# Two transformer blocks on one core: the first block's query projections without the meta tokens, and the decay and rate products of the second block one tile later

## The chip, the cores and the metric

The kernel runs on one core of a Trainium2 chip. The metric is device time in microseconds (us) for one execution. Lines named L1036 and the like are lines of the kernel before. Engines: PE is TensorE, ACT is ScalarE, DVE is VectorE, POOL is GpSimd, SP is the engine that issues most transfers.

## The reference, cut to what matters

`x` is 256 tokens of 1024 features. The first block puts 16 meta tokens ahead of them (272 tokens of context, `CTX`), makes all projections from one normalised input, and runs a pooling mixer and two attentions of six heads each over the 272 tokens. Its output keeps only the 256 tokens of `x`:

```python
h = jnp.concatenate([meta, x, jnp.zeros(...)], axis=1)
a = rmsnorm(h, norm1[i])
proj = a @ w_in[i]
u, qf, kf, vf, fl, qs, ks_, vs = jnp.split(proj, IN_SPLITS, axis=-1)
...
return h[:, N_META:N_META + s_len]
```

So keys and values are needed for all 272 tokens, and the queries `qf` and `qs` for the 256 tokens alone. With one layer, no result of a meta token's query reaches the output.

The second block works on the 256 tokens. Its time mix makes a decay and a rate from two narrow projections:

```python
p = p + mu * (p_prev - p)
r, k, v, dw, da, dg = _split(p, RWKV_SIZES)
w_log = -jax.nn.softplus(-(w0 + jnp.tanh(dw) @ w2)) - 0.5
decay = jnp.exp(-jnp.exp(w_log))
a = jax.nn.sigmoid(a0 + da @ a2)
g = jax.nn.sigmoid(dg) @ g2
```

## The kernel before, in words

The program is written engine by engine, each with its own list of instructions in fixed order, and semaphores between them. Features lie on partitions, tokens along the free axis. Each fp32 weight tile (128 columns of output, 8 parts of 128 inputs, `KT` = 8) is split into a rounded part and a rest: ACT makes `w_hi` (`split_hi`, L1552), DVE makes `w_lo` (`split_lo`, L2037) and counts `w_split`. The activations are split in the same way (`act_hi`, `act_lo`). A tile is then 8 × 3 = 24 matmuls (`part_products`, L597 to L599). Four split tiles are kept (`SLOTS`), and weights come from memory in blocks of two tiles into a ring of two blocks (`RING`); SP may load a block once DVE has split the tiles of the block two before.

**First projections.** There are 21 tiles (`TILES1`) of 272 tokens. Tile t goes to bank t % 2 of the accumulation memory; DVE takes it out in `take_first` (L2075) and counts `proj1_copied`; PE waits for tile t - 2 to be taken before it makes tile t. The query tiles are `QS` = (2, 8, 14) and `QF` = (4, 10, 16). Attention work of three rounds stands between the tiles: `sb_logits`, `fox_scores`, `sb_sums`, `fox_turn` and others. All of them read queries as `META:CTX`. `sb_sums` (L802) needs what ACT and DVE make of the logits (`sb_logarithms`, L1594; `sb_rests`, L2101).

**Second projections.** There are 25 tiles (`TILES2`) of 256 tokens. Tile 0 (`WA0`) carries `dw` and `da`, tile 1 (`G0`) `dg`; both are made together, part by part, while their input is normalised. Tile 2 (`GL0`) is narrow and made by `narrow_products` (L616). Tile t goes to bank t % 2, tile 2 to bank 6 (`bank2`). Tiles 0 and 1 are shifted by a token: ACT scales them into `shift_buf` (L1864), DVE adds the rest (L2433) and counts `shifted`. ACT's order at the first tiles is: shift scale of tile 0, `w_hi` of tile 4, tanh of `dw` into `lora_w` (L1880, counts `lora_inputs`), shift scale of tile 1, `w_hi` of tile 5, sigmoid of `dg` (L1883), a copy of tile 2 (L1867, `branch_copied`), `w_hi` of tile 6, then, behind `lora_products`, eight sigmoids (L1888) that read what `decay_and_rate` has made, then the sigmoid of the folded tile 2 (L1871), which counts `proj2_plain`. DVE's order is: add for tile 0, `w_lo` of tile 4, add for tile 1, `w_lo` of tile 5.

`decay_and_rate` (L1036, L1037) multiplies `lora_w` and `da` with 128-column weights into banks 2 to 5. `gates` (L1044) stands ahead of tile 5 and waits for `proj2_plain` of tile 2. PE waits ahead of tile 3 for `shifted` of tile 1, since both use bank 1. In the middle of tile 3 stands the fold of tile 2 (L1153), which waits for `branch_copied`.

Of the kernel before, what the change touches and what calls it, by code (L numbers as in the profile page):

```python
# [22 lines left out]
KT = D // P  # L23
SEQ = 256
META = 16
CTX = META + SEQ
# [8 lines left out]

FL0, U0 = 0, 19
KS, QS, KF, QF, VS, VF = (tuple(range(n, U0, 6)) for n in range(1, 7))
TILES1 = 21
POOL_WINDOWS = (2, 4, 8, 16)

# [26 lines left out]
SLOTS = 4  # L67
# [4 lines left out]
def blocks_of(tiles):  # L72
    return -(-tiles // 2)
# [3 lines left out]
B_IN1 = 0  # L77
B_OUT1 = B_IN1 + blocks_of(TILES1)
B_UP1 = B_OUT1 + KT // 2
# [8 lines left out]
T_IN1 = 0  # L88
T_OUT1 = T_IN1 + TILES1
T_UP1 = T_OUT1 + KT  # L90
# [75 lines left out]
def normed(name, k):  # L166

    return FEEDING.index(name) * KT + k + 1
# [104 lines left out]
def build_program(nc, xT, weights, consts, vecs, out):  # L273
# [3 lines left out]
    def S(name):  # L277
        if name not in sems:
            sems[name] = ctx.enter_context(nc.semaphore(name))
        return sems[name]  # L280

    def sb(name, shape):
        return ctx.enter_context(nc.sbuf_tensor(name, shape, F32))
# [4 lines left out]
    with ctx:  # L288
# [7 lines left out]
        nrm = sb("nrm", [P, 2, CTX])  # L296
# [7 lines left out]
        act_hi, act_lo = acts[:, 0], acts[:, 1]  # L304
# [6 lines left out]
        ps = ctx.enter_context(nc.psum_tensor("ps", [P, 8, 512], F32))  # L311
# [45 lines left out]
        def carve(at, *shape, parts=P, mem=arena):  # L357
            n = int(np.prod(shape))
            names = " ".join("abcd"[:len(shape)])
            return mem[0:parts, at:at + n].rearrange(f"p ({names}) -> p {names}",  # L360
                                                       **dict(zip("abcd", shape))), at + n

        proj, at = carve(0, TILES1, CTX)
        vtok, at = carve(at, 3, 12, HD)
# [226 lines left out]
        def _(pe):  # L593
            def part_products(dst, slot, k, hi, lo, first, last):


                pe.matmul(dst, w_hi[:, slot, k, :], hi, start=first, stop=False, skip_group_check=True)  # L597
                pe.matmul(dst, w_hi[:, slot, k, :], lo, start=False, stop=False, skip_group_check=True)  # L598
                return pe.matmul(dst, w_lo[:, slot, k, :], hi, start=False, stop=last, skip_group_check=True)  # L599

            def tile_products(dst, slot, n, first=None, between=None):


                for k in range(KT):
                    if first is not None:
                        pe.wait_ge(S("normed"), normed(first, k))
                    mm = part_products(dst, slot, k, act_hi[:, k, 0:n], act_lo[:, k, 0:n], k == 0, k == KT - 1)
                    if between is not None and k < KT - 1:
                        between(k)
                return mm  # L610
# [263 lines left out]
            def sb_values(r):  # L874
                if r > 0:
                    pe.wait_ge(S("head_root"), r)
                weighted_values(r, *by_block(sb_pT), sb_pTm, 0, 0, "sb_out")
# [6 lines left out]
            def head_sums(r):  # L884

                pe.wait_ge(S("head_squares"), r + 1)
                pe.matmul(ps[:, 7, :], C("head_ones"), hsq[:, 2 * r:2 * r + 2, :].rearrange("p a b -> p (a b)"),
                          start=True, stop=True).then_inc(S("head_sums"), 1)

            for t in range(TILES1):  # L890
                r, at = (t - 1) // 6, (t - 1) % 6

                if at == 0 and r > 0:
                    sb_sums(r - 1)
                    if r > 1:
                        head_sums(r - 2)
                if at == 1 and r > 0:
                    turn_values(r - 1)
                if at == 2 and r > 0:
                    fox_turn(r - 1)  # L900
                    sb_values(r - 1)
                if at == 4 and r > 0:
                    fox_values(r - 1)

                def between(k):
                    if at == 3 and 0 <= r < 3 and k in (0, 2, 4):
                        sb_logits(r, k // 2)
                    if at == 5 and 0 <= r < 3 and k in (0, 1, 3, 4):
                        fox_scores(r, k // 3, k % 3)

                pe.wait_ge(S("w_split"), T_IN1 + t + 1)
                if t >= 2:
                    projected(t - 2)
                tile_products(ps[:, t % 2, 0:CTX], (T_IN1 + t) % SLOTS, CTX, "norm1" if t == 0 else None, between)\
                    .then_inc(S("proj1_ready"), 1)
                if t == 0:
                    first_sums(4, KT)
# [22 lines left out]
            sb_values(2)  # L940
            projected(TILES1 - 1)
            pe.wait_ge(S("normed"), normed("mixer1", 3))
# [6 lines left out]
            for t in range(2):  # L949
                mm = pe.matmul(ps[:, 4, t * SEQ:(t + 1) * SEQ], V("pool_w", t * P, P), pool_s[:, 0, t, META:CTX],  # L950
                               start=True, stop=True, skip_group_check=True)
# [23 lines left out]
            for at, k in enumerate((0, KT - 2, KT - 1)):  # L975
# [4 lines left out]
                mm = pe.matmul(ps[:, 3, 0:SEQ], C("ones"), sq_gained[:, k, :], start=(at == 0), stop=(at == 2))  # L980
            mm.then_inc(S("norm_sums"), 1)

            for at, k in enumerate((4, 5, 6, 7, 0)):
# [4 lines left out]
                mm = pe.matmul(ps[:, 2, 0:SEQ], C("ones"), sq_plain[:, k, :], start=(at == 0), stop=(at == 4))  # L988
# [120 lines left out]
            for k in range(KT):  # L1109
                pe.wait_ge(S("normed"), normed("norm4", k))  # L1110
                for t in range(2):
                    mm = part_products(ps[:, t, 0:SEQ], (T_IN2 + t) % SLOTS, k, act_hi[:, k, 0:SEQ],
                                       act_lo[:, k, 0:SEQ], k == 0, k == KT - 1)
# [1 line left out]
                        mm.then_inc(S("proj2_ready"), 1)  # L1115

            for t in range(2, TILES2):
                if t == 3:
                    decay_and_rate()
                if t == 5:  # L1120
                    pe.wait_ge(S("proj2_plain"), plain_upto(GL0))
                    gates()
                if t == 6:
                    pe.wait_ge(S("lora_sigmoids"), 1)
                    turn_values(VS1, True)
                if t == 12:
                    turn_values(VW1, False)
                if t == 14:
                    pe.wait_ge(S("values_kept"), 2)
                    pe.wait_ge(S("key_squares"), 2)  # L1130
                    sums_by_head(scr, 0, "key_sums")
                if t == 16:
                    pe.wait_ge(S("key_sums_kept"), 1)
                    pe.wait_ge(S("key_squares"), 4)
                    sums_by_head(scr, 1, "key_sums")
                if t % 2 and 0 <= (t - 7) // 2 < UNITS:
                    nsa_scores((t - 7) // 2)
                if t % 2 == 0 and 0 <= (t - 10) // 2 < UNITS:
                    nsa_turn((t - 10) // 2)
                if t % 2 and 0 <= (t - 11) // 2 < UNITS:  # L1140
                    nsa_values((t - 11) // 2)
                pe.wait_ge(S("w_split"), T_IN2 + t + 1)

                if t > 2 and is_shifted(t - 2):
                    pe.wait_ge(S("shifted"), shifted_upto(t - 2))
                elif t > 4:
                    pe.wait_ge(S("proj2_plain"), plain_upto(t - 2))

                def between(k):
                    if t == GL0 + 1 and k == 3:  # L1150

                        pe.wait_ge(S("branch_copied"), 1)
                        pe.matmul(ps[0:32, bank2(GL0), SEQ:2 * SEQ], C("fold32"), proj2[:, GL0, :], start=True,  # L1153
                                  stop=True, skip_group_check=True).then_inc(S("branch_folded"), 1)

                if t == GL0:
                    mm = narrow_products(ps[:, bank2(t), 0:SEQ])
                else:
                    mm = tile_products(ps[:, bank2(t), 0:SEQ], (T_IN2 + t) % SLOTS, SEQ, None, between)
                mm.then_inc(S("proj2_ready"), 1)  # L1160
# [348 lines left out]
            for at, k in enumerate((0, KT - 2, KT - 1)):  # L1509
                if k == 0:  # L1510
                    pe.wait_ge(S("squares_gathered"), KT - 3)
                else:
                    pe.wait_ge(S("norm_squares"), (nth("norm6") - 1) * KT + k + 1)
                mm = pe.matmul(ps[:, norm_bank("norm6"), 0:SEQ], C("ones"), sq[:, k, 0:SEQ], start=(at == 0),
                               stop=(at == 2))
# [4 lines left out]
        def _(act):  # L1520
# [135 lines left out]

            for t in range(TILES1):
                split_hi(T_IN1 + t + SLOTS)
# [371 lines left out]
        def _(dve):  # L2030
# [39 lines left out]
            def take_first(t):  # L2070

                dve.wait_ge(S("proj1_ready"), t + 1)
                n = 6 if t == FL0 else P
                scale = HD ** -0.5 if t in QS + QF else 1.0
                dve.scalar_tensor_tensor(proj[0:n, t, :], ps[0:n, t % 2, 0:CTX], scale, nrm[0:n, 1, 0:CTX],  # L2075
                                         ALU.mult, ALU.mult).then_inc(S("proj1_copied"), 1)


# [350 lines left out]
            for t in range(TILES2):  # L2429
                if is_shifted(t):  # L2430
                    k = shifted_upto(t) - 1
# [390 lines left out]
```

## Time and profile before

| | us |
|---|---|
| median of 3 runs | 721.71 |
| lowest and highest of them | 720.74, 725.04 |
| the profiled execution | 720.93 |
| its span | 718.9 |
| PE busy, of the span | 696.6 |
| DVE busy | 522.8 |
| ACT busy | 416.4 |
| mean granted clock of TensorE | 0.996 |

Busy time is the union of the records of an engine. Matmul records overlap: a matmul is shown with its whole passage through the array, so the pace of a row of matmuls is read from start to start, not from the length of one. A bracket behind a record gives the idle time of the engine ahead of it and who ended it. The span is some 2 us less than the time of the execution.

### The profile page before, as it was taken

How to read it: one execution, taken by the hardware profiler on the slowest of the kernel's cores; microseconds unless marked ns; L12 is line 12 of the kernel's file. 1: busy time of each engine (PE TensorE's matmuls, PEld its weight loads, DVE VectorE, ACT ScalarE, POOL GpSimd, SP SyncE). 2: the span in 40 equal slices, each digit the busy share in tenths (PEclk: the TensorE clock that was granted, in tenths of full speed). 3: DMA queues.
4: the chain of work that ended last, by engine and by line, in shares of the span. 5: the costliest groups of instructions: out<-in, count | busy, mean ns of one | idle time of the engine just before them, and what ended most of it. 6: DMA issues, size and time to landing. Idle time of an engine off the chain costs nothing.

```text
span 718.9 us, 15450 instructions
## 1 busy us (share of the span) xinstructions
PE 696.6 (97%) x6106; PEld 606.0 (84%) x6106; DVE 522.8 (73%) x957; ACT 416.4 (58%) x738; POOL 15.8 (2%) x23
## 2 busy tenths in 40 slices
PE   6999999999999999998999999998999999999996
PEld 5877778988888888888898888787988888888885
DVE  4574647678989996447677896776678999985456
ACT  5565555575756665436887765444575666665332
POOL 0000000020000000000100000000110000000000
PEclk9999999999999999999999999999999999999999
DMA  6542322536665555552443351411335555545531
GB/s 228 209 143 78 118 96 81 173 122 234 250 216 210 204 204 176 185 199 92 170 175 119 118 176 67 172 62 61 118 131 196 201 198 206 180 175 193 210 124 58
DMA packets 16735, 113.73 MB, mean 158 GB/s; under 512 B 2000, under 2 KB 2128, under 8 KB 3632
## 3 DMA queue, kind: packets, MB, share of 16 engines
q1 hardware_dynamic: 15984, 109.22, 42.8%
q0 software_dynamic: 704, 3.85, 1.6%
q8 instruction: 35, 0.57, 0.3%
q14 instruction: 12, 0.10, 0.0%
HBM read 112.01 MB, written 1.05 MB: 157 GB/s over the span
## 4 chain that ended last, share of the span: by engine, by line
PE 85%; DVE 6%; ACT 4%; issue 2%; DMA 2%; DVEq 0%; SPq 0%; ACTq 0%
PE ps L622 22%; PE ps L624 11%; PE ps L684 9%; PE ps L597 8%; PE ps L599 7%; PE ps L598 7%; PE ps L686 5%; PE ps L1019 2%; PE ps L1006 2%; ACT w_hi L1552 1%; DVE w_lo L2037 1%; DMA ring<-in_weights 1%; PE ps L1087 1%; DMA vec<-in_vecs 1%; DVE acts L2239 1%
## 5 line engine op out<-in xcount | busy, mean ns | idle before, releaser
L2037 DVE TENSOR_TENSOR w_lo<-ring,w_hi 128x1024 fp32r<-128x1024 f32 x193 | 235.4, 1221 | 97.6 <-ACT w_hi L1552 96.3
L1552 ACT ACTIVATE w_hi<-ring 128x1024 fp32r<-128x1024 f32 x193 | 203.3, 1055 | 114.9 <-PE ps L686 51.5
L622 PE MATMUL ps<-acts,w_hi 128*128 128x512 f32 x704 | 246.6, 393 | 0.8 <-ACT act_in L1705 0.7
L624 PE MATMUL ps<-acts,w_lo 128*128 128x256 f32 x704 | 197.4, 280 | 0.0
L622 PEld LDWEIGHTS ps<-acts,w_hi 128*128 128x128 f32 x704 | 132.2, 188 | 31.6 <-DVE acts L2239 1.9
L597 PE MATMUL ps<-acts,w_hi 128*128 128x256 f32 (+1 forms) x456 | 136.3, 299 | 1.8 <-DVE acts L2622 0.7
L624 PEld LDWEIGHTS ps<-acts,w_lo 128*128 128x128 f32 x704 | 132.3, 188 | 0.1
L599 PE MATMUL ps<-acts,w_lo 128*128 128x256 f32 (+1 forms) x456 | 129.5, 284 | 0.0
L598 PE MATMUL ps<-acts,w_hi 128*128 128x256 f32 (+1 forms) x456 | 129.2, 283 | 0.0
L597 PEld LDWEIGHTS ps<-acts,w_hi 128*128 128x128 f32 x456 | 85.8, 188 | 13.2 <-issue 9.1
L684 PE MATMUL ps<-hid,w_hi 128*128 (+1 forms) x272 | 94.4, 391 | 0.0
L598 PEld LDWEIGHTS ps<-acts,w_hi 128*128 128x128 f32 x456 | 86.0, 189 | 0.8 <-issue 0.7
L599 PEld LDWEIGHTS ps<-acts,w_lo 128*128 128x128 f32 x456 | 86.0, 189 | 0.0
L686 PE MATMUL ps<-hid,w_lo 128*128 (+1 forms) x272 | 76.2, 280 | 0.0
L684 PEld LDWEIGHTS ps<-hid,w_hi 128*128 128x128 f32 x272 | 50.9, 187 | 11.2
L686 PEld LDWEIGHTS ps<-hid,w_lo 128*128 128x128 f32 x272 | 51.4, 189 | 0.0
L1756 ACT ACTIVATE hid<-f 128x256 f32 (+1 forms) x44 | 18.4, 419 | 32.4 <-DVE f L2288 32.4
L2075 DVE SCALAR_TENSOR_TENSOR arena<-ps,nrm 128x272 f32<-128x272 f32 (+1 forms) x21 | 9.1, 435 | 27.2 <-PE ps L599 26.8
L1749 ACT ACTIVATE yT<-ps 128x256 f32<-128x256 f32 x44 | 16.6, 377 | 20.7 <-PE ps L624 20.7
L1744 ACT ACTIVATE yT<-ps 128x256 f32<-128x256 f32 x44 | 16.7, 378 | 16.4 <-PE ps L624 16.3
L2270 DVE TENSOR_TENSOR yT<-ps,yT 128x256 f32<-128x256 f32 x44 | 18.5, 420 | 7.1 <-ACT yT L1744 7.1
L1747 ACT ACTIVATE f<-yT 128x256 f32<-128x256 f32 x44 | 18.4, 417 | 6.1 <-DVE yT L2273 5.2
(389 smaller groups left out, 937.2 us busy)
## 6 DMA issues: line engine op xcount, KB each, us to landing
ring<-in_weights SPq DMA_DIRECT2D x101, 1024.0 KB, 4.8
res<-in_xT SPq DMA_DIRECT2D x2, 544.0 KB, 4.2
ring<-in_weights SPq DMA_DIRECT2D x2, 512.0 KB, 5.8
cst<-in_consts POOLq DMA_DIRECT2D x1, 1024.0 KB, 5.1
out_features<-yT SPq DMA_DIRECT2D x4, 256.0 KB, 2.2
cst<-in_consts POOLq DMA_DIRECT2D x1, 945.5 KB, 4.8
vec<-in_vecs POOLq DMA_DIRECT2D x1, 677.0 KB, 4.2
cst<-in_consts POOLq DMA_DIRECT2D x1, 656.0 KB, 9.9
```

The costliest lines, as they stand in the source:

```text
L597: pe.matmul(dst, w_hi[:, slot, k, :], hi, start=first, stop=False, skip_group_check=True)
L598: pe.matmul(dst, w_hi[:, slot, k, :], lo, start=False, stop=False, skip_group_check=True)
L599: return pe.matmul(dst, w_lo[:, slot, k, :], hi, start=False, stop=last, skip_group_check=True)
L622: pe.matmul(ps[:, bank, :].rearrange("p (x t) -> p x t", x=2), w_hi[:, slot, k, :], acts[:, :, at, 0:SEQ], start=(k == 0), stop=(k == KT - ...
L624: return pe.matmul(ps[:, bank, 0:SEQ], w_lo[:, slot, k, :], act_hi[:, at, 0:SEQ], start=False, stop=(k == KT - 1), skip_group_check=True)
L684: pe.matmul(ps[:, down_bank(f), :].rearrange("p (x t) -> p x t", x=2), w_hi[:, t % SLOTS, f, :], both, start=(d == 0), stop=False, skip_gr ...
L686: mm = pe.matmul(ps[:, down_bank(f), 0:SEQ], w_lo[:, t % SLOTS, f, :], hi, start=False, stop=False, skip_group_check=True)
L1552: act.activation(w_hi[:, t % SLOTS].rearrange("p k c -> p (k c)"), ring[:, b % RING, half].rearrange("p k c -> p (k c)"), ACT.Copy)\
L1747: act.activation(sig[:, m, :], gated[:, m, :], ACT.Sigmoid).then_inc(S("sigmoid"), 1)
L1756: act.activation(dst, sig2[:, m, :], ACT.Copy).then_inc(S("hid_rounded"), 1)
L2037: dve.tensor_tensor(w_lo[:, t % SLOTS].rearrange("p k c -> p (k c)"), ring[:, b % RING, half].rearrange("p k c -> p (k c)"), w_hi[:, t % S ...
L2270: dve.tensor_tensor(gated[:, m, :], ps[:, 2 * m, 0:SEQ], cross[:, m, 0, :], ALU.add)\
```

## The change

The query tiles of the first projections are made and taken out for tokens 16 to 271 alone (`first_token`). `decay_and_rate` moves on PE from ahead of tile 3 to ahead of tile 4 of the second projections. No instruction is added and none is left out.

```diff
+def first_token(t):
+    return META if t in QS + QF else 0
...
-            def tile_products(dst, slot, n, first=None, between=None):
+            def tile_products(dst, slot, n, first=None, between=None, c0=0):
...
-                    mm = part_products(dst, slot, k, act_hi[:, k, 0:n], act_lo[:, k, 0:n], k == 0, k == KT - 1)
+                    mm = part_products(dst, slot, k, act_hi[:, k, c0:n], act_lo[:, k, c0:n], k == 0, k == KT - 1)
...
-                tile_products(ps[:, t % 2, 0:CTX], (T_IN1 + t) % SLOTS, CTX, "norm1" if t == 0 else None, between)\
+
+                c0 = first_token(t)
+                tile_products(ps[:, t % 2, c0:CTX], (T_IN1 + t) % SLOTS, CTX, "norm1" if t == 0 else None, between, c0)\
                     .then_inc(S("proj1_ready"), 1)
...
             for t in range(2, TILES2):
-                if t == 3:
+                if t == 4:
                     decay_and_rate()
...
-                dve.scalar_tensor_tensor(proj[0:n, t, :], ps[0:n, t % 2, 0:CTX], scale, nrm[0:n, 1, 0:CTX],
+                ts = slice(first_token(t), CTX)
+                dve.scalar_tensor_tensor(proj[0:n, t, ts], ps[0:n, t % 2, ts], scale, nrm[0:n, 1, ts],
                                          ALU.mult, ALU.mult).then_inc(S("proj1_copied"), 1)
```

PE's instructions from tile 2 to tile 4 of the second projections, before (L616 makes tile 2, L1036 and L1037 are `decay_and_rate`, L597 to L599 the tiles, L1153 the fold; "waits" names semaphores):

```order
L616 MATMUL ps<-act_in,f 32x256 [waits w_split]
L616 MATMUL ps<-act_in,f 32x256 x7
L1036 MATMUL ps<-scratch,vec 128x256 [waits lora_inputs]
L1037 MATMUL ps<-arena,vec 128x256
...
L597 MATMUL ps<-acts,w_hi 128x256 [waits shifted,w_split]
L598 MATMUL ps<-acts,w_hi 128x256
L599 MATMUL ps<-acts,w_lo 128x256
...
L1153 MATMUL ps<-arena,cst 32x256 [waits branch_copied]
```

The same place in the changed kernel, whose lines have moved by 6 to 8 (L622 is the old L616, L1044 and L1045 are `decay_and_rate`):

```order
L622 MATMUL ps<-act_in,f 32x256 [waits w_split]
L622 MATMUL ps<-act_in,f 32x256 x7
L603 MATMUL ps<-acts,w_hi 128x256 [waits shifted,w_split]
L604 MATMUL ps<-acts,w_hi 128x256
L605 MATMUL ps<-acts,w_lo 128x256
...
L1161 MATMUL ps<-arena,cst 32x256 [waits branch_copied]
...
L1044 MATMUL ps<-scratch,vec 128x256 [waits lora_inputs]
L1045 MATMUL ps<-arena,vec 128x256
...
L603 MATMUL ps<-acts,w_hi 128x256 [waits w_split]
```

Tile 3, with its wait for `shifted`, now stands directly behind the narrow tile 2, and the eight decay and rate matmuls stand behind tile 3. On ACT and DVE nothing moves here.

## Rows read from the trace of the kernel before

**Rows 1.** The page: busy us, share of the span, instructions.
```profile
PE 696.6 (97%) x6106; PEld 606.0 (84%) x6106; DVE 522.8 (73%) x957; ACT 416.4 (58%) x738; POOL 15.8 (2%) x23
```

**Rows 2.** Timeline of PE, second and last matmul of tile 7 (start us, us, what).
```profile
48.48 0.29 PE L598 MATMUL ps<-acts,w_hi 128*128 128x272 f32 x1
51.24 0.29 PE L599 MATMUL ps<-acts,w_lo 128*128 128x272 f32 x1
```

**Rows 3.** Timeline of PE, second and last of 24 matmuls of 256 columns.
```profile
122.59 0.28 PE L598 MATMUL ps<-gap,w_hi 128*128 128x256 f32 x1
125.22 0.28 PE L599 MATMUL ps<-gap,w_lo 128*128 128x256 f32 x1
```

**Rows 4.** Chain of waits through the first round (start us, us, what).
```profile
19.64 1.14 DVE w_lo L2037
...
20.80 7.81 DMA ring<-in_weights
...
40.95 0.60 DVE hid L2101
```

**Rows 5.** Timeline of PE, the first `sb_sums`; in brackets idle us and releaser.
```profile
41.69 0.47 PE L802 MATMUL ps<-gap 128*128 128x512 f32 x1 [0.39 <-DVE hid L2101]
```

**Rows 6.** Stretches: us, busy us (instructions) of PE, PEld, DVE, ACT, POOL, granted clock, DMA share, GB/s.
```profile
44.60:120.00 75.40, 75.40 (x516) 59.48 (x516) 41.19 (x73) 43.69 (x80) 0.00 (x0) 1.00 0.31 110
```

**Rows 7.** Timeline of PE, tiles 2 to 5 of the second projections.
```profile
347.53 1.07 PE L616 MATMUL ps<-act_in,f 128*32 128x256 f32 x16
349.33 0.48 PE L1036 MATMUL ps<-scratch,vec 64*128 64x256 f32 x1 [0.72 <-ACT scratch L1880]
...
350.94 0.38 PE L1036 MATMUL ps<-scratch,vec 64*128 64x256 f32 x1
...
351.25 0.38 PE L597 MATMUL ps<-acts,w_hi 128*128 128x256 f32 x1
...
354.94 0.28 PE L597 MATMUL ps<-acts,w_hi 128*128 128x256 f32 x1
...
357.78 1.89 PE L1044 MATMUL ps<-scratch,vec 128*128 128x256 f32 x8
359.32 0.47 PE L597 MATMUL ps<-acts,w_hi 128*128 128x256 f32 x1
```

**Rows 8.** Timeline of ACT, same place.
```profile
348.87 0.40 ACT L1880 ACTIVATE scratch<-arena 64x256 f32<-64x256 f32 x1
349.18 0.46 ACT L1864 ACTIVATE arena<-ps,vec 128x256 f32<-128x256 f32 x1
...
353.06 1.06 ACT L1552 ACTIVATE w_hi<-ring 128x1024 fp32r<-128x1024 f32 x1 [1.71 <-DMA ring<-in_weights]
354.02 1.55 ACT L1888 ACTIVATE f<-ps,vec 128x256 f32<-128x256 f32 x4
...
356.88 0.36 ACT L1871 ACTIVATE arena<-ps 24x256 f32<-24x256 f32 x1
...
362.54 0.38 ACT L1873 ACTIVATE arena<-ps 128x256 f32<-128x256 f32 x1 [0.51 <-PE ps L599]
```

**Rows 9.** Timeline of DVE, same place.
```profile
349.00 1.23 DVE L2037 TENSOR_TENSOR w_lo<-ring,w_hi 128x1024 fp32r<-128x1024 f32 x1 [0.35 <-ACT w_hi L1552]
350.14 0.48 DVE L2433 SCALAR_TENSOR_TENSOR arena<-ps,cst,arena 128x256 f32<-128x256 f32 x1
```

**Rows 10.** Timeline of PE, its two idle times between tile 5 and the last tile.
```profile
376.87 0.88 PE L1087 MATMUL ps<-cst,arena 128*128 128x128 f32 x6 [0.26 <-DVE arena L2412]
420.29 0.88 PE L1087 MATMUL ps<-cst,arena 128*128 128x128 f32 x6 [0.41 <-DVE arena L2412]
```

**Rows 11.** Stretches for the clock, columns as in rows 6.
```profile
474.50:477.90 3.40, 3.40 (x98) 3.18 (x98) 2.05 (x3) 1.62 (x3) 0.00 (x0) 1.00 0.88 296
477.90:481.30 3.40, 3.02 (x90) 2.84 (x82) 1.38 (x5) 1.50 (x3) 0.00 (x0) 0.50 0.05 17
334.60:338.00 3.40, 2.21 (x13) 1.43 (x12) 2.92 (x9) 3.32 (x10) 0.00 (x0) 1.00 0.00 0
```

## The prediction

> **What bounds the kernel now.** I read the page first: PE is busy 696.6 of 718.9 us [rows 1], so nearly every microsecond that PE spends or waits is in the time, and what ACT, DVE or the transfers do counts only where PE waits for them. Next I read the two places that the change touches.
>
> In the first projections the question is where PE is truly the bound. From 44.6 to 120.0 us it is busy 75.40 of 75.40 [rows 6]: there a shorter tile shortens the time. Ahead of 41.69 it is not. PE idles 0.39 us at the first `sb_sums` and is released by DVE [rows 5], and the chain of waits behind that release goes from DVE's L2101 back over a weight transfer of 7.81 us to DVE's split at 19.64 [rows 4], past query tiles 2 and 4 without touching them.
>
> In the second projections I read PE, ACT and DVE side by side around tile 3. PE ends the narrow tile 2 at 347.53 + 1.07 = 348.60, idles 0.72 us until ACT's tanh (348.87 + 0.40 = 349.27) and starts `decay_and_rate` at 349.33 [rows 7, 8]. That idle time is what a later place for the block could remove. But tile 3 has a wait of its own: `shifted` of tile 1. ACT scales that tile from 349.18 to 349.64, DVE is then still at a split until 349.00 + 1.23 = 350.23 and does the shift at 350.14 to 350.62 (records overlap a little) [rows 8, 9]. Before the change nothing shows of this wait, as PE is in `decay_and_rate` until tile 3 starts at 351.25.
>
> **Query tiles of 256 columns.** Between the second and the last matmul of a tile lie 22 paces. With 272 columns they take 51.24 - 48.48 = 2.76 us, 125.5 ns each [rows 2]; with 256 columns 125.22 - 122.59 = 2.63 us, 119.5 ns each [rows 3]. The change saves 6.0 ns on 24 × 6 = 144 matmuls, 0.86 us of PE. Tiles 2 and 4 lie ahead of the wait at 41.69: their 0.29 us goes into that wait, which becomes about 0.7 us. Left are tiles 8, 10, 14 and 16: 96 × 6.0 ns = **0.58 us saved**. Bounds: nothing, should operands that begin at column 16 cost as much as the columns save (rows for that operand of a tile do not exist), and 0.86 us, should the first two tiles count as well. DVE's six copies of 256 instead of 272 columns are hidden in any case: PE does not wait for a copy there [rows 6].
>
> The rows show 6.0 ns for 16 columns. The Trainium skill ("TensorE: Matmul & The Clock Gate", section "Wait — 56ns, not 53.3ns?") gives a warm matmul as N ÷ 2.4 GHz plus about 2.5 ns. By that 16 columns would be 6.7 ns and the four tiles 0.64 us, an estimate from that page; its 109 ns for 256 columns does not agree with this trace's 119.5, so the rows decide.
>
> **`decay_and_rate` a tile later.** Step by step, with the distances from start to start of [rows 7]: `decay_and_rate` to tile 3 is 1.92 us, tile 3 to tile 4 is 3.69, tile 4 to `gates` 2.84, `gates` to tile 5 1.54.
>
> 1. Tile 3 no longer waits for the tanh, but for the shift, which nothing in the change makes earlier (ACT and DVE there hang on their own earlier work). With the 0.06 us from release to start that rows 7 and 8 show for the tanh, it starts at 350.62 + 0.06 = 350.68, 0.57 us earlier than 351.25. PE idles 350.68 - 348.60 = 2.08 us in place of 0.72: the wait is **replaced by one 1.36 us longer**.
> 2. `decay_and_rate`, which issues matmuls alone and no transfer, then starts at 350.68 + 3.69 = 354.37, its inputs long ready, and tile 4 at 356.29 where it was 354.94: +1.35 us.
> 3. Behind this waits ACT. Its last product ended at about 350.94 + 0.38 = 351.32, 1.99 us after the first began; now at 356.36. ACT's eight sigmoids L1888, which began at 354.02 behind `w_hi` of tile 6 (that wait for a transfer hid the products before) [rows 8], begin at 356.40, 2.38 us later. Queued behind them on ACT are L1871 and the splits of tiles 7 and 8. L1871 ends at 356.88 + 0.36 + 2.38 = 359.62.
> 4. PE ends tile 4 at 356.29 + 2.84 = 359.13, but `gates` needs L1871: it starts at 359.68, a new wait of 0.55 us. Against 357.78 that is **+1.90 us**, and tile 5 starts at 361.22.
> 5. ACT had 0.51 us to spare ahead of the copy of tile 5 [rows 8]: its delay of 2.38 shrinks to 1.9 us there, level with PE's. DVE's splits and its scan follow ACT and have some microseconds until PE asks for tile 7 or 8. The transfer for tiles 10 and 11 waits on DVE's split of tile 7 and moves with it. So nothing beyond 1.90 is added, and up to the last tile PE idles only twice, 0.26 and 0.41 us, both for work that itself hangs on PE's earlier tiles [rows 10], so nothing is given back.
>
> Bounds for this part: +1.35 us, if `gates` is not held, and +2.38 us, if ACT's whole delay reaches PE. I take 1.90, the middle step, since each of its waits has a row.
>
> **Sum:** -0.58 + 1.90 = +1.3 us. On the profiled execution (720.93) that is 722.2; it lies 0.8 us under the median of the runs shown (721.71), on which the sum would be 723.0. I forecast **722.5 us**. A measurement of this kernel tells about 1% (7.2 us) from no change, so this is "same" on any of these readings. The forecast's own range is 721.4 (720.93 - 0.86 + 1.35) to 724.1 (721.71 + 2.38).
>
> **Rivals.**
>
> *The wait is really gone, and the kernel is faster.* Were the shift of tile 1 over when PE ends tile 2, tile 3 would follow at once, and `decay_and_rate` would find its inputs ready: -0.72 us there, and L1888 would start near its old time. With -0.58 that gives 720.93 - 1.3 = 719.6. What decides is the end of DVE's shift: with it before about 349.3 us tile 4 starts no later than before, after that later. The trace has 350.62, with a full split of 1.23 us ahead of it on DVE [rows 9]. For it speaks only that such orders between ACT and DVE can move by a fraction of a us in another execution. Chance 0.12.
>
> *Given back later.* The 1.9 us are swallowed by the waits of [rows 10] and by slack in the recurrence behind the projections; then the first part alone is left: 720.3. Against it: the waits between are 0.67 us together, and hang on PE. Chance 0.10.
>
> *The clock falls.* The longer idle time brings TensorE to its lower level. The trace has one such stretch in mid-kernel: from 477.9 to 481.3 the granted clock was 0.50 (1.2 GHz of 2.4), behind 3.4 us full of small matmuls, while around the 1.19 us of idle time near 336 it stayed at 1.00 [rows 11]. Like that one, a stretch of 3.4 us at half speed would cost at most 1.7 us more: 720.93 + 1.3 + 1.7 = 723.9. The idle time of 2.08 us would be the longest on PE between its start and its end, directly behind the narrow tile, so no row excludes a fall there. Chance 0.10. The Trainium skill ("TensorE: Matmul & The Clock Gate", section "What's actually happening") says that half speed is the default and that only recent activity of the array keeps the full clock; by that rule this rival's mechanism is the change's own doing.
>
> *The narrower tiles bring nothing* (the change's first part does not do what it says, as the pace is set by something other than columns): +1.9 alone, 722.8. Chance 0.05.
>
> The forecast keeps 0.63. All cases lie within 1%. The three runs shown spread over 4.3 us by themselves, which widens the range upward and is most of what could carry it over a bound. **Range 719.8 to 725.2 us.** Faster by over 1%: 0.02; within 1%: 0.95; slower by over 1%: 0.03.
>
> **What the profile after would show.** Tiles 2, 4, 8, 10, 14 and 16 at 256 columns with some 119.5 ns from start to start; PE's idle time at the first `sb_sums` near 0.7 us; no idle time ahead of `decay_and_rate`, but about 2.1 us ahead of tile 3, released by DVE's shift, and about 0.5 us ahead of `gates`, released by ACT; sigmoids L1888 directly behind the products; the distance from the narrow tile to tile 5 longer by 1.9 us; clock 1.00 throughout that place. The prediction is wrong if tile 3 starts before 349.3 us on that scale, if `gates` is not held, or if the idle times further on shrink.

## The result, and the profile after

| | before | changed | ratio (95% interval) |
|---|---|---|---|
| median of 12 runs each, us | 721.36 | 723.72 | 1.0028 (1.0017 to 1.0038) |
| the same kernels in a later comparison, 35 and 12 runs | 721.54 | 722.69 | 1.0021 (1.0009 to 1.0033) |
| profiled execution: span, us | 718.9 | 721.5 | |

The change costs 1.5 to 2 us by the ratios (1.2 and 2.4 us by the medians; the ratios are not the quotients of the medians), a quarter of a per cent: within 1%, and clear of the noise. The page after, which answers to [rows 1]:

```profile
PE 695.2 (96%) x6106; PEld 604.2 (84%) x6106; DVE 524.0 (73%) x957; ACT 417.1 (58%) x738; POOL 15.7 (2%) x23
```

PE has 1.4 us less to do in a span that is 2.6 us longer. Both of the change's places show. First, the query tiles; timeline of PE, the second and the last matmul of tile 8 (start us, us, what), for [rows 2, 3]:

```profile
48.91 0.29 PE L604 MATMUL ps<-acts,w_hi 128*128 128x256 f32 x1
51.51 0.28 PE L605 MATMUL ps<-acts,w_lo 128*128 128x256 f32 x1
```

22 paces in 2.60 us are 118.2 ns each, against 125.5 with 272 columns. The wait ahead of the first `sb_sums` ([rows 5]) grew from 0.39 to 0.53 us, and the first gate matmul stands behind:

```profile
42.12 0.47 PE L808 MATMUL ps<-gap 128*128 128x512 f32 x1 [0.53 <-DVE hid L2110]
150.91 0.51 PE L628 MATMUL ps<-acts,w_hi 128*128 128x512 f32 x1 [0.38 <-ACT act_in L1713]
```

From the one to the other it is 108.79 us, where before it was 151.26 - 41.69 = 109.57: **0.78 us saved**. Second, the start of the second projections on PE, for [rows 7]:

```profile
347.40 1.07 PE L622 MATMUL ps<-act_in,f 128*32 128x256 f32 x16
350.65 0.35 PE L603 MATMUL ps<-acts,w_hi 128*128 128x256 f32 x1 [2.18 <-DVE arena L2442]
354.39 0.48 PE L1044 MATMUL ps<-scratch,vec 64*128 64x256 f32 x1
356.32 0.39 PE L603 MATMUL ps<-acts,w_hi 128*128 128x256 f32 x1
359.72 1.99 PE L1052 MATMUL ps<-scratch,vec 128*128 128x256 f32 x8 [0.31 <-ACT arena L1879]
361.36 0.47 PE L603 MATMUL ps<-acts,w_hi 128*128 128x256 f32 x1
```

The idle time of 0.72 us ahead of `decay_and_rate` is gone. In its place PE idles 2.18 us ahead of tile 3, released by DVE's shift (L2442, the old L2433), and 0.31 ahead of `gates`, released by ACT's fold sigmoid. Let D be the distance from the start of the narrow tile 2 to the start of tile 5. It was 359.32 - 347.53 = 11.79 us and is 361.36 - 347.40 = 13.96: **2.17 us lost**. ACT and DVE at that place, for [rows 8, 9]:

```profile
352.92 1.06 ACT L1560 ACTIVATE w_hi<-ring 128x1024 fp32r<-128x1024 f32 x1 [1.70 <-DMA ring<-in_weights]
356.44 1.57 ACT L1896 ACTIVATE f<-ps,vec 128x256 f32<-128x256 f32 x4 [2.46 <-PE ps L1045]
...
359.31 0.36 ACT L1879 ACTIVATE arena<-ps 24x256 f32<-24x256 f32 x1
...
364.59 0.38 ACT L1881 ACTIVATE arena<-ps 128x256 f32<-128x256 f32 x1 [0.29 <-PE ps L605]
```

```profile
348.88 1.23 DVE L2045 TENSOR_TENSOR w_lo<-ring,w_hi 128x1024 fp32r<-128x1024 f32 x1 [0.36 <-ACT w_hi L1560]
350.02 0.48 DVE L2442 SCALAR_TENSOR_TENSOR arena<-ps,cst,arena 128x256 f32<-128x256 f32 x1
```

DVE's shift ends at 350.50 behind a full split, and PE starts 0.15 us later. ACT now waits 2.46 us for the decay products (L1044, L1045), where before their wait was hidden behind a transfer. It has caught up by the copy of tile 5, ahead of which it idles 0.29 us. Further on nothing changes up to 422 us; the two idle times of [rows 10] stand at the same size, 2.05 us later than before:

```profile
378.92 0.88 PE L1095 MATMUL ps<-cst,arena 128*128 128x128 f32 x6 [0.26 <-DVE arena L2421]
422.34 0.88 PE L1095 MATMUL ps<-cst,arena 128*128 128x128 f32 x6 [0.41 <-DVE arena L2421]
```

### The profile page after: what moved, and what is told of

Read it like the earlier page. It is cut to its first block, busy times and chain, and to the rows that moved or that the text cites. A ratio compares the mean times of both kernels' runs of the same rounds, so it can differ in the third digit from the quotient of the medians.

```text
span 721.5 us, 15450 instructions
## 1 busy us (share of the span) xinstructions
PE 695.2 (96%) x6106; PEld 604.2 (84%) x6106; DVE 524.0 (73%) x957; ACT 417.1 (58%) x738; POOL 15.7 (2%) x23
## 4 chain that ended last, share of the span: by engine, by line
PE 80%; DVE 8%; ACT 6%; DMA 3%; issue 3%; DVEq 0%; SPq 0%; ACTq 0%
PE ps L628 20%; PE ps L630 10%; PE ps L690 9%; PE ps L603 7%; PE ps L605 6%; PE ps L604 6%; PE ps L692 4%; PE ps L1027 2%; DMA ring<-in_weights 2%; DVE w_lo L2045 2%; ACT w_hi L1560 2%; PE ps L1014 1%; PE ps L1095 1%; DMA vec<-in_vecs 1%; DVE acts L2248 1%
## 5 line engine op out<-in xcount | busy, mean ns | idle before, releaser
L2084 DVE SCALAR_TENSOR_TENSOR arena<-ps,nrm 128x272 f32<-128x272 f32 (+2 forms) x21 | 9.0, 431 | 28.4 <-PE ps L605 26.7
```

## The experiments

Times are compared with the kernel before on the same chip. `decay_only`, `query_only`, `after_bank7` and `after_fold_first` share one set of its runs (median 721.08); `after_again` (the changed kernel once more, the 1.0021 of the table), `after_filled`, `early_queries` and `best` share another (721.54). D is read from each trace.

| kernel | ratio (95% interval) | D, us | longest idle of PE in D |
|---|---|---|---|
| before | | 11.79 | 0.72, tanh |
| changed, two traces | 1.0028, 1.0021 | 13.96, 13.96 | 2.18, shift |
| decay_only | 1.0045 (1.0026 to 1.0065) | 15.46 | 2.17, shift |
| query_only | 0.9993 (0.9983 to 1.0002) | 11.77 | 0.71, tanh |
| after_bank7 | 1.0006 (0.9988 to 1.0023) | 13.23 | 1.17, copy of tile 2 |
| after_fold_first | 1.0025 (1.0010 to 1.0039) | 14.88 | 2.17, shift |
| after_filled | 1.0012 (1.0002 to 1.0021) | 13.87 | 0.30, fold sigmoid |
| early_queries | 1.0002 (0.9991 to 1.0013) | 11.77 | 0.71, tanh |
| best | 0.9971 (0.9961 to 0.9981) | 11.18 | none shown |

**The two parts apart.** `decay_only`:

```diff
-                if t == 3:
+                if t == 4:
                     decay_and_rate()
```

> The kernel before with one edit: decay_and_rate ahead of tile 4 instead of tile 3. D is the distance from the start of the narrow tile 2 to the start of tile 5 on PE: 11.79 us before, 13.96 us after the change. Theory (PE is held by the shift of tile 1, then by ACT ahead of gates): D 13.9 to 14.1, PE idle 2.1 to 2.2 us ahead of tile 3, time +1.9 to +2.7 us against before, ratio about 1.003. Rival (the loss comes from elsewhere, the query tiles included): D near 12 and a ratio of 1.000 to 1.001.

Measured: 724.83 against 721.08 us, +3.75 where +1.9 to +2.7 was expected. `query_only` is the changed kernel with that line back at `t == 3`.

> The kernel before with the query tiles of 256 columns alone. Theory (only the four query tiles behind 41.7 us count): from the first sb_sums to the last matmul of the first projections 0.6 to 0.8 us less than before, the wait at the first sb_sums longer, time -0.3 to -0.8 us, ratio 0.9990 to 0.9996. Rival 1 (all six count): -0.9 to -1.1. Rival 2 (nothing gained): 1.000 and no shorter distance.

Measured: 720.65 against 721.08 us; the interval takes in no difference, but the trace has the distance (columns as before):

```profile
41.61 0.47 PE L808 MATMUL ps<-gap 128*128 128x512 f32 x1 [0.53 <-DVE hid L2110]
150.39 0.50 PE L628 MATMUL ps<-acts,w_hi 128*128 128x512 f32 x1 [0.37 <-ACT act_in L1713]
```

108.78 us, again 0.79 less than before. So the loss is the moved block's and the query tiles pay a third of it back. But `decay_only` lost more than the theory gave, and its trace tells why. Timeline of PE, then the stretches at that place (columns as in [rows 6]; granted clock behind the busy times):

```profile
347.39 1.07 PE L616 MATMUL ps<-act_in,f 128*32 128x256 f32 x16
350.62 0.36 PE L597 MATMUL ps<-acts,w_hi 128*128 128x256 f32 x1 [2.17 <-DVE arena L2433]
355.87 0.48 PE L1036 MATMUL ps<-scratch,vec 64*128 64x256 f32 x1
...
362.85 0.47 PE L597 MATMUL ps<-acts,w_hi 128*128 128x256 f32 x1
```

```profile
351.10:354.50 3.40, 3.40 (x14) 2.37 (x14) 1.09 (x2) 1.16 (x2) 0.00 (x0) 0.51 0.76 282
354.50:358.00 3.50, 3.50 (x29) 2.90 (x29) 0.73 (x1) 0.09 (x1) 0.00 (x0) 1.00 0.38 159
```

Directly behind the idle time the granted clock is 0.51 for 3.4 us (the lower level of 1.2 GHz), and PE does 14 matmuls there where the next stretch has 29. Tile 3 takes 355.87 - 350.62 = 5.25 us to `decay_and_rate`, against 354.39 - 350.65 = 3.74 after the change: 1.5 us more. That was my rival of the falling clock.

**Does the shift of tile 1 set the start of tile 3?** `after_bank7` gives tile 3 a bank of its own:

```diff
-    return 6 if t == 2 else t % 2
+    return {2: 6, 3: 7}.get(t, t % 2)
...
-                    pe.wait_ge(S("proj2_plain"), plain_upto(GL0))
+                    pe.wait_ge(S("proj2_plain"), plain_upto(3))
                     gates()
...
+                if t == 5:
+                    pe.wait_ge(S("shifted"), 2)
-                if t > 2 and is_shifted(t - 2):
+                if t > 3 and is_shifted(t - 2):
```

> The changed kernel, with tile 3 of the second projections in bank 7 instead of bank 1, so that it need not wait for the shift of tile 1 (gates, which use bank 7, now wait until tile 3 is copied). Theory (the wait for the shift is what the move of decay_and_rate laid bare): the 2.18 us of idle time ahead of tile 3 shrink below 0.3, gates are then held by ACT for about 0.9 us, D (13.96 after, 11.79 before) is 12.2 to 12.5, time 1.5 to 1.8 us under the changed kernel, ratio to before 0.999 to 1.0005. Rival (ACT's late sigmoids alone set D, wherever tile 3 starts): D stays at 13.5 or more.

Measured: 721.85 against 721.08 us. Timeline of PE:

```profile
346.16 1.07 PE L622 MATMUL ps<-act_in,f 128*32 128x256 f32 x16
347.16 0.38 PE L603 MATMUL ps<-acts,w_hi 128*128 128x256 f32 x1
350.01 0.62 PE L1163 MATMUL ps<-arena,cst 128*32 128x256 f32 x2 [1.17 <-ACT arena L1877]
357.75 1.99 PE L1052 MATMUL ps<-scratch,vec 128*128 128x256 f32 x8 [0.56 <-ACT arena L1883]
359.39 0.47 PE L603 MATMUL ps<-acts,w_hi 128*128 128x256 f32 x1
```

Tile 3 follows the narrow tile without any wait, so the bank was what held it. D is 13.23 and not the 12.2 to 12.5 that I expected: I had not looked at the fold inside tile 3, which waits for ACT's copy of tile 2, and about half of the idle time that was taken away came back as that wait of 1.17 us. The wait ahead of `gates`, which in bank 7 need the copy of tile 3 (L1883) too, also grew, from 0.31 to 0.56 us.

**Does ACT's order hold `gates`?** `after_fold_first` moves the fold's sigmoid ahead of the eight sigmoids:

```diff
                 if t == 2:
+                    act.wait_ge(S("branch_folded"), 1)
+                    act.activation(proj2[0:24, GL0, :], ps[0:24, bank2(GL0), SEQ:2 * SEQ], ACT.Sigmoid)\
+                        .then_inc(S("proj2_plain"), 1)
                     act.wait_ge(S("lora_products"), 1)
```

> The changed kernel, with ACT's sigmoid of the folded tile 2 (which gates wait for) ahead of the eight sigmoids behind lora_products. Theory (gates are held 0.3 to 0.55 us by that order): no idle time ahead of gates, D 13.4 to 13.6 instead of 13.96, ratio to before 1.001 to 1.0025. Rival (tile 5 then waits for the copy of tile 3, which stands behind the eight sigmoids): D stays at 13.9.

Its trace has half clock behind the idle time of 2.17 us as well, so D as a whole (14.88, expected 13.4 to 13.6) tells nothing:

```profile
351.20:354.60 3.40, 3.40 (x15) 2.37 (x14) 1.19 (x1) 1.32 (x2) 0.00 (x0) 0.53 0.85 289
```

The part behind `decay_and_rate` does:

```profile
355.23 0.48 PE L1044 MATMUL ps<-scratch,vec 64*128 64x256 f32 x1
357.16 0.38 PE L603 MATMUL ps<-acts,w_hi 128*128 128x256 f32 x1
360.11 1.89 PE L1052 MATMUL ps<-scratch,vec 128*128 128x256 f32 x8
361.65 0.47 PE L603 MATMUL ps<-acts,w_hi 128*128 128x256 f32 x1
```

From `decay_and_rate` to tile 5 it is 6.42 us, against 361.36 - 354.39 = 6.97 in the changed kernel, and no wait stands ahead of `gates`: 0.55 us less, the size of the fourth step. The rival's wait for the copy of tile 3 did not come.

**Is it the idle time that brings the clock down?** `after_again` is the changed kernel once more; `after_filled` puts useless work into the idle time, which shortens no wait:

```diff
+                if t == 3:
+                    for k in range(KT - 1):
+                        for x in range(2):
+                            pe.matmul(ps[:, 7, 0:SEQ], w_hi[:, (T_IN2 + t) % SLOTS, k, :], act_hi[:, k, 0:SEQ],
+                                      start=True, stop=True, skip_group_check=True)
```

> The changed kernel once more, unaltered. The traces of two kernels with the long idle time ahead of tile 3 (the one with decay_and_rate moved alone, and the one with the fold's sigmoid first) show a stretch of 3.4 us at half clock directly behind it, the trace of the changed kernel does not. Theory (the idle time brings the clock down in some executions and not in others): the trace here shows either, with 3.7 us from tile 3 to decay_and_rate at full clock or 5.2 us at half, and the times scatter over 4 us or more, ratio to before 1.002 to 1.004. Rival (the other kernels' half clock has a cause of their own): never here, and times as narrow as those of before, 720.1 to 722.

> The changed kernel, with 14 matmuls of tile 3's weights into the idle bank 7, whose result nobody reads, in the idle time ahead of tile 3. They take 14 x 0.12 = 1.7 of the 2.18 us and shorten no wait. Theory (the clock falls because PE idles there): no half clock between 345 and 365 us in the trace, the distance D from the narrow tile to tile 5 stays at 14.0, the median is 0.5 to 1.2 us under that of the changed kernel in the same call, and no run lies 4 us over before. Rival (the fall is chance, or comes from the kind of work there): half clock as often and the same median.

Neither trace has the half clock there, so no profile of the changed kernel itself shows it, and the trace of `after_again` decides nothing between its theory and its rival (its runs went from 721.69 to 725.47 us, wider than the rival's 720.1 to 722). Taken over all ten traces, half clock stands between 345 and 365 us in two of the four with this idle time and in none of the six without it.

What else can be compared are the runs, since each comes with its mean clock. In the changed kernel's 24 runs (two comparisons) 9 had a mean clock of 0.995 or less and took 724.3 us on average; the other 15 took 722.6. With `decay_only` and `after_fold_first`, which have the same idle time, it is 18 of 43 runs. In the kernels without it, `after_filled` left out, it is 16 of 110. With `after_filled` it is 1 of 12, and no run took more than 723.94 us, where the changed kernel reached 725.47 in the same comparison. Its idle time is filled while D stays long:

```profile
348.64 1.92 PE L1154 MATMUL ps<-acts,w_hi 128*128 128x256 f32 x14
350.77 0.39 PE L603 MATMUL ps<-acts,w_hi 128*128 128x256 f32 x1 [0.21 <-DVE arena L2447]
```

Its median (722.59) is only 0.1 us under that of `after_again` (722.69), against my 0.5 to 1.2, and the intervals of the two ratios (1.0012, 1.0021) overlap. So it is shown that half clock followed this idle time in two traces and cost 1.5 us there. The counts of runs support that filling the time prevents it; the medians do not settle it. A run's mean clock does not say where the clock was low. The trace of `after_bank7` has a mean clock of 0.994 and full clock around tile 3; its half clock lies near 480 us (columns as above):

```profile
480.00:484.00 4.00, 3.25 (x107) 3.25 (x110) 1.92 (x5) 0.85 (x2) 0.00 (x0) 0.50 0.01 4
```

Before itself has low runs, 9 of 35 in the later comparison, and they took 722.3 us on average where its other 26 took 721.2. So a low mean clock goes with a longer run without this idle time too.

**The query tiles ahead of the first wait.** `early_queries` is `query_only` with `first_token` giving 16 for tiles 2 and 4 alone.

> The kernel before with only the query tiles 2 and 4, the two ahead of the first sb_sums, at 256 columns. Theory (they stand in front of a wait that does not hang on them): the wait ahead of the first sb_sums is 0.1 to 0.3 us longer than the 0.39 of before, nothing behind it changes (109.6 us from there to the first matmul at 151), ratio 1.000. Rival (all six tiles count): -0.3 us, ratio 0.9996, with no longer wait there.

```profile
42.04 0.47 PE L808 MATMUL ps<-gap 128*128 128x512 f32 x1 [0.52 <-DVE hid L2110]
151.63 0.51 PE L628 MATMUL ps<-acts,w_hi 128*128 128x512 f32 x1 [0.38 <-ACT act_in L1713]
```

The wait is 0.13 us longer than before, from there to the gates it is 109.59 us (before 109.57), the ratio 1.0002. The place itself moves by 1.7 us from trace to trace (41.07 to 42.73 in ten traces), since it hangs on transfers; so 0.29 us could not be seen in the time. As a witness the longer wait is weak: in the eight traces with narrow tiles 2 and 4 it is 0.17 to 0.54 us, and 0.38 in `after_fold_first`, no longer than before's. And it is not always there. In `decay_only`, whose code is before's up to this place, DVE ended 1.64 us earlier than in before, and PE came to `sb_sums` last, with no idle time shown:

```profile
39.23 0.67 DVE L2101 TENSOR_TENSOR hid<-scratch,gap 16x512 fp32r<-16x512 f32 x1
41.07 0.40 PE L802 MATMUL ps<-gap 128*128 128x512 f32 x1
```

In such an execution the narrower tiles 2 and 4 would count. That they do not holds for nine of the ten traces, not as a rule.

**A version without the waits.** `best` joins what the others taught: query tiles of 256 columns, bank 7 for tile 3, `decay_and_rate` inside tile 3, and ACT's fold sigmoid and copy of tile 3 ahead of the eight sigmoids. The edits for bank 7 are those of `after_bank7` and are left out here; the eight sigmoids move with their wait.

```diff
-                if t == 4:
-                    decay_and_rate()
...
                 def between(k):
+                    if t == GL0 + 1 and k == 1:
+                        decay_and_rate()
...
                     act.activation(proj2[:, t, :], ps[:, bank2(t), 0:SEQ], ACT.Copy,
                                    scale=HD ** -0.5 if Q0 <= t < Q0 + 4 else 1.0).then_inc(S("proj2_plain"), 1)
+                if t == 3:
+                    act.wait_ge(S("lora_products"), 1)
...
                 if t + SLOTS < TILES2:
                     split_hi(T_IN2 + t + SLOTS)
...
-                if t == 2:
-                    act.wait_ge(S("lora_products"), 1)
```

> Query tiles as in the change; tile 3 of the second projections in bank 7; decay_and_rate inside tile 3, behind its second part, when the tanh is just done; ACT does the fold's sigmoid and the copy of tile 3 ahead of the eight sigmoids. Theory (each of PE's waits named has its cause removed): no idle time over 0.3 us between the narrow tile and tile 5, D 11.0 to 11.5 (11.79 before, 13.96 after), no half clock there, with the query tiles' 0.6 to 0.8 us a time 1.0 to 1.5 us under before, ratio 0.998 to 0.999. Rival (ACT's order gives the delay back further on, ahead of tiles 7 to 9): D as said, but idle time of PE or a longer distance between tile 5 and 420 us, ratio 0.9995 or more.

Measured: 719.38 us against 721.54, ratio 0.9971 (0.9961 to 0.9981), **2.1 us faster than before** and better than I expected. Timeline of PE:

```profile
346.38 1.07 PE L622 MATMUL ps<-act_in,f 128*32 128x256 f32 x16
347.38 0.38 PE L603 MATMUL ps<-acts,w_hi 128*128 128x256 f32 x1
348.28 0.48 PE L1044 MATMUL ps<-scratch,vec 64*128 64x256 f32 x1
350.21 0.39 PE L603 MATMUL ps<-acts,w_hi 128*128 128x256 f32 x1
...
356.02 1.89 PE L1052 MATMUL ps<-scratch,vec 128*128 128x256 f32 x8
357.56 0.47 PE L603 MATMUL ps<-acts,w_hi 128*128 128x256 f32 x1
```

PE goes from the narrow tile to tile 5 without an idle time, D is 11.18. 0.61 us from here and 0.8 from the query tiles make 1.4 us; the other 0.7 of the 2.1 us I cannot place, and the interval (1.4 to 2.8 us) takes the sum in. In the two traces 0.60 us of the difference lies ahead of the first `sb_sums` (41.09 against 41.69), a place that moves by more than that by itself. The clock may be a part as well: none of `best`'s 12 runs had a mean clock of 0.995 or less, and against before's 26 runs above that its mean is 1.7 us less (719.54 against 721.20). ACT gives nothing back further on: from tile 5 to the first idle time of [rows 10] it is 17.55 us in `best` (375.11 - 357.56) as in before (376.87 - 359.32).

## Why the prediction was right, point by point

The forecast, +1.3 us with 722.5 as the likeliest time, had the sign, the mechanism and the range. The measured time is 723.72 us, the change +2.0 us (1.2 to 2.7) in the first comparison and +1.5 (0.6 to 2.4) in the second.

- *What bounds the kernel.* Right: at both places PE's own distances set the time, and ahead of the first `sb_sums` they do not in nine of ten traces; in the trace of `decay_only` they do.
- *Query tiles.* The choice of four tiles out of six fits the traces, with the exception just named; the wait ahead of the first `sb_sums` grew to 0.53 us and not to the 0.7 forecast. The size was 0.58, measured 0.78: a tile of 24 matmuls gains 7.3 ns a matmul rather than 6.0, and tiles with attention work in between gain a little more (tile 10, with the fp32 logits inside, takes 0.21 us less). The pace that I took for 256 columns was that of the output projection, 119.5 ns; the query tiles themselves run at 118.2.
- *Steps 1 and 2, the wait replaced by a longer one.* Right, confirmed by taking the shared bank away. Idle time 2.18 where 2.08 was forecast. From the start of the narrow tile (0.13 us earlier in this trace) it is 3.25 us to tile 3 where the sum had 3.15, and 6.99 to `decay_and_rate` where it had 6.84. The release by DVE took 0.15 us, not 0.06.
- *Steps 3 and 4, ACT's sigmoids late and `gates` held.* Right. L1896 (the old L1888) started 9.04 us behind the start of the narrow tile, forecast 8.87. The idle time ahead of `gates` shows as 0.31 and not 0.55, but tile 4 to `gates` took the forecast 3.4 us, and with ACT's order changed the place was 0.55 us shorter.
- *Step 5, level again at tile 5, and nothing given back.* Right up to 422 us in its form: tile 5 starts +2.17 and not +1.90 later, and the same two idle times as in [rows 10] follow. Of the 0.27 us, 0.10 lies ahead of tile 3 and 0.10 between `gates` and tile 5 (1.64 us where 1.54 was taken).
- *The sum.* At these two places the trace gives -0.78 + 2.17 = +1.4, forecast +1.3. That it fits so closely is luck in part: the tiles saved 0.20 us more and the moved block cost 0.27 us more than forecast. That only about 1% can be told from no change was too cautious: the intervals here reach 0.1% to either side, and +1.5 to +2.0 us stands clear of no change.
- *The rival of the clock.* Its chance of 0.10 was too low for the kernels with this idle time: half clock stood behind it in two of their four traces, and cost 1.5 us where at most 1.7 was forecast. It comes in some executions and is not an alternative for all of them, as my rival had put it. The runs of the second comparison can be set side by side: with a mean clock above 0.995 the changed kernel took 722.5 us and before 721.2, 1.3 us apart, the forecast's sum; at 0.995 or less 724.0 and 722.3, 1.7 us apart. So the clock can have raised the measured change, but how much of it is the clock's at this place stays open: before has low runs of its own, and the changed kernel's two traces, with no half clock anywhere in mid-kernel, took 723.56 and 724.21 us. The Trainium skill ("TensorE: Matmul & The Clock Gate", section "What's actually happening") says that half speed is the default and that recent activity keeps the full clock. The two falls behind the idle time agree with that; by itself it does not tell why two other traces with the same idle time kept 1.00, nor why the clock fell in before's trace behind 3.4 us in which PE was busy throughout [rows 11].
- *The faster rival* failed for the reason given: DVE's shift stands behind a split. *Given back later* did not occur.

The profiled execution's span is 2.6 us longer, not 1.4. The rest lies outside the change's places: 0.43 us in the start that hangs on transfers (42.12 against 41.69), 0.2 in an idle time ahead of the matmul at 178.78 (0.48 in `decay_only`, whose code is before's up to there, so not the change's doing), and 0.6 behind 422 us, told below.

## What to carry to other kernels

Before moving a block out of a wait, ask what the next block waits for when the moved one no longer covers it: here tile 3's wait for its bank had been invisible behind `decay_and_rate`. Read each engine's queue at that place, waits inside the next block too (the fold in tile 3 cost me about half of the idle time won in `after_bank7`); removing one wait bared another, and only with all of them removed was the place shorter than before (11.18 against 11.79 us). An idle time on TensorE of some 2 us can cost more than itself, in some executions, by the slower clock behind it (1.5 us in two of four traces here). And a wait that one trace shows need not be there in the next: read more than one before you say that work ahead of it is free.

## What the runs showed of the hardware that I had not expected

In the stretch of small matmuls around 480 us the clock of the array mattered little. In before's trace the clock is at half there [rows 11], in the trace after it is not:

```profile
479.90:483.30 3.40, 1.93 (x96) 1.80 (x92) 1.34 (x5) 1.40 (x3) 0.00 (x0) 1.00 0.03 7
```

The same place, PE, before and then after (first column start):

```profile
480.63 1.04 PE L1006 MATMUL ps<-scratch,yT 64*64 64x64 f32 x17 [0.38 <-issue]
```

```profile
482.68 0.73 PE L1014 MATMUL ps<-scratch,yT 64*64 64x64 f32 x17 [1.47 <-issue]
```

It comes 2.05 us later after the change, as much as 60 us earlier, although PE had half the clock in one and the full clock in the other: with the full clock the wait put down to "issue" (no releaser in the profile) is 1.47 instead of 0.38. So half clock cost nothing in this pair up to this matmul. That the two agree to the hundredth is chance, since the distance over the whole stretch changes from trace to trace by itself. From the idle time near 420 us to the first matmul of the next projection, behind 494 us, the ten traces have:

| half clock in this stretch | us |
|---|---|
| none (`best`, `after_filled`, `after_again`, `decay_only`, after) | 75.73, 75.87, 76.21, 76.35, 76.49 |
| some 3.4 us (`query_only`, before, `early_queries`) | 75.70, 75.88, 76.86 |
| some 7 us (`after_fold_first`, `after_bank7`) | 77.20, 76.56 |

Some 3.4 us at half clock cost nothing that stands out of this scatter; elsewhere, behind the idle time ahead of tile 3, they cost 1.5 us. Some 7 us may cost a few tenths, two traces are too few to say. The last 0.6 us of the profiled execution after (498.83 - 422.34 against 496.17 - 420.29) lie here, and what sets them, and the "issue" waits, stays open.
